# Two-group encoder step on one core: the last layer norm applied with frames on partitions

## The diff under test

In sweep 3 of the last product TensorE now also transposes the tiles of X that sweeps 0 to 2 finished (nine blocks, behind the chunks that TAIL_BEHIND names), after ScalarE has multiplied them by the gain; ScalarE copies the transposed blocks to ZT. The last four tiles are transposed after the sums. The norm is then applied with frames on partitions: the inverse deviation is turned from a row into three columns by three small matmuls, and the remaining terms, minus mean times inverse deviation times gain, plus offset, are a product over two rows (TERMS by LN_ROWS) into PSUM, 12 blocks in fp32. One VectorE operation for each block multiplies the transposed block by its column and adds the product. The offset and gain rows are loaded by two small DMAs. The bridging matmuls after the sums stay, and two more are added.

```diff
+    XG = SQX[:, 4:8, :]
+    TERMS = RELU[0:2, 0, :]
+    LN_ROWS = RAW[0:2, (CHUNKS - 4) % SLOTS, :]
+    TOKENS = ((0, P), (P, P), (TP, TS))
+    CORRECTION_BANKS = (2, 3, 7)
...
     TensorE
+        TAIL_BEHIND = {0: (0, 1), 1: (2, 3), 2: (4, 5), 4: (6,), 5: (7,), 6: (8,)}
+        def tail_tile(n):
+            q, t = n // 3, n % 3
+            at, rows = TOKENS[t]
+            pe.wait_ge(sem("tail_g"), q + 1)
+            if n >= 2:
+                pe.wait_ge(sem("tail_out"), n - 1)
+            for k in range(4):
+                last = nc.tensor.transpose(ps[0:rows, 6 + n % 2, k * P:(k + 1) * P],
+                                           X[:, 4 * q + k, at:at + rows], ID)
+            last.then_inc(sem("tail_T"), 1)
...
+                    if last == "ln12":
+                        for n in TAIL_BEHIND.get(j, ()):
+                            tail_tile(n)
...
+        last_quad()
+        keep_clock(2)
+        pe.wait_ge(sem("tail_rs"), 1)
+        for t, (at, rows) in enumerate(TOKENS):
+            last = nc.tensor.matmul(ps[0:rows, 5, t:t + 1], RS[0:1, at:at + rows], ID[0:1, 0:1], start=True, stop=True)
+        last.then_inc(sem("rs_cols"), 1)
+        pe.wait_ge(sem("tail_rs"), 2)
+        pe.wait_ge(sem("ln_rows"), 32)
         for n in range(12):
             t, q = n // 4, n % 4
-            pe.wait_ge(*reached("ln12_x", 4 * q + 4))
-            for k in range(4):
-                last = nc.tensor.transpose(ps[0:rows, n % 4, k * P:(k + 1) * P],
-                                           X[:, 4 * q + k, t * P:t * P + rows], ID)
+            if n >= 3:
+                pe.wait_ge(sem("y_out"), n - 2)
+            nc.tensor.matmul(ps[0:rows, CORRECTION_BANKS[n % 3], :], TERMS[:, at:at + rows],
+                             LN_ROWS[:, q * 512:(q + 1) * 512], start=True, stop=True).then_inc(sem("correction"), 1)
...
     ScalarE
+            def scaled_quad(q):
+                act.wait_ge(chunk_split, PHASES[name] + (20, 20, 28)[q])
+                act.wait_ge(*reached(f"{ln}_sq", q + 1))
+                for k in range(4 * q, 4 * q + 4):
+                    last = A(X[:, k, :], X[:, k, :], ACT.Copy, scale=LNG(l, s, k))
+                last.then_inc(sem("tail_g"), 1)
...
-        last_affine("ln12", 1, 2)
+        for t, (_, n) in enumerate(TOKENS):
+            act.wait_ge(sem("tail_T"), 10 + t)
+            A(ZTL[0:n, t, :], ps[0:n, (0, 1, 6)[t], :], ACT.Copy).then_inc(sem("tail_out"), 1)
...
     VectorE
-        spread("ln12", (0, 4), (4, 8))
-        scaled("ln12", 0, 0, 4)
-        scaled("ln12", 1, 4, 8)
-        for n in (2, 3):
-            centre("ln12", n, 4 * n, 4 * n + 4)
-            scaled("ln12", n, 4 * n, 4 * n + 4)
...
+        V.reciprocal(RS[:, :], RS[:, :]).then_inc(sem("tail_rs"), 1)
+        dve.wait_ge(sem("tail_rs"), 1)
+        V.scalar_tensor_tensor(out=TERMS[0:1, :], in0=ps[0:1, 4, 0:T], scalar=-1.0, in1=RS[0:1, :], op0=ALU.mult,
+                               op1=ALU.mult).then_inc(sem("tail_rs"), 1)
+        dve.wait_ge(sem("rs_cols"), 1)
+        for t, (_, rows) in enumerate(TOKENS):
+            ins = V.tensor_copy(RS_COLS[0:rows, t:t + 1], ps[0:rows, 5, t:t + 1])
+        chain(ins)
+        for n in range(12):
...
+            dve.wait_ge(sem("correction"), n + 1)
+            V.scalar_tensor_tensor(out=YST[0:rows, t, q * 512:(q + 1) * 512],
+                                   in0=ZTL[0:rows, t, :] if q == 3 else ZT[0:rows, t, q, :],
+                                   scalar=RS_COLS[0:rows, t:t + 1], in1=ps[0:rows, CORRECTION_BANKS[n % 3], :],
+                                   op0=ALU.mult, op1=ALU.add).then_inc(sem("y_out"), 1)
```

More of the change, by code:

```diff
@@ L169, in build @@
     SPN = sb("SPN", [P, D], lay["XL"] + 9 * KB)
-    YST = area("YST", [P, 3, D], 18432)
+    YST = area("YST", [P, 3, D], 0)
+    ZT = area("ZT", [P, 3, 3, 512], Y_AT + NK * TW * 4)
+    ZTL = area("ZTL", [P, 3, 512], 24 * KB)
     ps = nc.alloc_psum_tensor("ps", [P, 8, 512], f32)
@@ L235, in build @@
     CHUNKS = c
+    XG = SQX[:, 4:8, :]
+    TERMS = RELU[0:2, 0, :]
+    RS_COLS = SMALL[:, 376:379]
+    LN_ROWS = RAW[0:2, (CHUNKS - 4) % SLOTS, :]
+    TOKENS = ((0, P), (P, P), (TP, TS))
+    CORRECTION_BANKS = (2, 3, 7)
     load_sem = [sem(f"chunk_loaded{s}") for s in range(SLOTS)]
@@ L342, in _ @@
                 down(f"{dn}{l}", kt_view(a["mlp_down"][l])[:, 32 * half:32 * half + 32, :])
+        sp.wait_ge(chunk_used, CHUNKS - 3)
+        for n, w in enumerate((a["ln_g"], a["ln_b"])):
+            sp.dma_start(LN_ROWS[n:n + 1, :], w[1, 2:3, :]).then_inc(sem("ln_rows"), 16)
     GATHERED = {PHASES["kpe"]: 2} | {PHASES["uq"] + n: 4 for n in range(4)}
@@ L519, in keep_clock, with last_quad @@
                 nc.tensor.matmul(ps[:, 7, :], ID, CST[:, C_COS:C_COS + 512], start=True, stop=True)
+        TAIL_BEHIND = {0: (0, 1), 1: (2, 3), 2: (4, 5), 4: (6,), 5: (7,), 6: (8,)}
[9 more added lines that the diff above has]
+            last.then_inc(sem("tail_T"), 1)
+        def last_quad():
+            pe.wait_ge(sem("tail_g"), 5)
+            pe.wait_ge(sem("tail_out"), 9)
+            for t, (at, rows) in enumerate(TOKENS):
+                for k in range(4):
+                    last = nc.tensor.transpose(ps[0:rows, (0, 1, 6)[t], k * P:(k + 1) * P], XG[:, k, at:at + rows], ID)
+                last.then_inc(sem("tail_T"), 1)
         def down_body(name, up, i, shift=None, last=None):
@@ L933, in _ @@
         mlp(1)
+        last_quad()
+        keep_clock(2)
+        pe.wait_ge(sem("tail_rs"), 1)
+        for t, (at, rows) in enumerate(TOKENS):
+            last = nc.tensor.matmul(ps[0:rows, 5, t:t + 1], RS[0:1, at:at + rows], ID[0:1, 0:1], start=True, stop=True)
+        last.then_inc(sem("rs_cols"), 1)
+        pe.wait_ge(sem("tail_rs"), 2)
+        pe.wait_ge(sem("ln_rows"), 32)
         for n in range(12):
             t, q = n // 4, n % 4
-            rows = 128 if t < 2 else 32
-            pe.wait_ge(*reached("ln12_x", 4 * q + 4))
-            if n >= 4:
-                pe.wait_ge(sem(f"y_out{n % 2}"), n // 2 - 1)
-            for k in range(4):
-                last = nc.tensor.transpose(ps[0:rows, n % 4, k * P:(k + 1) * P],
-                                           X[:, 4 * q + k, t * P:t * P + rows], ID)
-            last.then_inc(sem("yT"), 1)
+            at, rows = TOKENS[t]
+            if n >= 3:
+                pe.wait_ge(sem("y_out"), n - 2)
+            nc.tensor.matmul(ps[0:rows, CORRECTION_BANKS[n % 3], :], TERMS[:, at:at + rows],
+                             LN_ROWS[:, q * 512:(q + 1) * 512], start=True, stop=True).then_inc(sem("correction"), 1)
     @block.scalar
@@ L1165, in statistics, with tail_tiles @@
         def statistics(name, ln, l, s):
-            sq = SQ_OF[ln]
+            sq, final = SQ_OF[ln], ln == "ln12"
+            def scaled_quad(q):
[4 more added lines that the diff above has]
+                last.then_inc(sem("tail_g"), 1)
+            def tail_tiles(ns):
+                for n in ns:
+                    q, t = n // 3, n % 3
+                    rows = TOKENS[t][1]
+                    act.wait_ge(sem("tail_T"), n + 1)
+                    A(ZT[0:rows, t, q, :], ps[0:rows, 6 + n % 2, :], ACT.Copy).then_inc(sem("tail_out"), 1)
             act.wait_ge(*reached(f"{ln}_stat", 1))
@@ L1176, in statistics @@
                 A(sq[:, 4 * q:4 * q + 4, :], X[:, 4 * q:4 * q + 4, :], ACT.Square).then_inc(sem(f"{ln}_sq"), 1)
+                if final and q == 1:
+                    scaled_quad(0)
+                    scaled_quad(1)
+            if final:
+                tail_tiles(range(4))
+                scaled_quad(2)
+                tail_tiles((4, 5))
             act.wait_ge(*reached(f"{name}_out0", 4))
             A(sq[:, 12:14, :], X[:, 12:14, :], ACT.Square).then_inc(sem(f"{ln}_sq"), 1)
+            if final:
+                for k in (12, 13):
+                    last = A(XG[:, k - 12, :], X[:, k, :], ACT.Copy, scale=LNG(l, s, k))
+                last.then_inc(sem("tail_g"), 1)
+                tail_tiles((6, 7, 8))
             act.wait_ge(*reached(f"{name}_out1", 4))
             A(sq[:, 14, :], X[:, 14, :], ACT.Square).then_inc(sem(f"{ln}_sq"), 1)
+            if final:
+                A(XG[:, 2, :], X[:, 14, :], ACT.Copy, scale=LNG(l, s, 14))
             act.wait_ge(*reached(f"{name}_out1", 5))
             A(sq[:, 15, :], X[:, 15, :], ACT.Square).then_inc(sem(f"{ln}_sq"), 1)
+            if final:
+                A(XG[:, 3, :], X[:, 15, :], ACT.Copy, scale=LNG(l, s, 15)).then_inc(sem("tail_g"), 1)
             act.wait_ge(*reached(f"{ln}_stat", 3))
@@ L1254, in affine @@
                 A(PXH[:, k0:k1, 0:T], X[:, k0:k1, :], ACT.Copy).then_inc(sem(f"{ln}_high"), 1)
[L1256 to L1260, removed]
         def cross_attention(l):
@@ L1409, in _ @@
         mlp(1)
-        last_affine("ln12", 1, 2)
[L1411 to L1421, removed]
+        for t, (_, n) in enumerate(TOKENS):
+            act.wait_ge(sem("tail_T"), 10 + t)
```

(31 more changed lines are left out.)

## What the kernel has to compute

```python
def layer_norm(x, g, b):
    mu = jnp.mean(x, -1, keepdims=True)
    var = jnp.mean(jnp.square(x - mu), -1, keepdims=True)
    return (x - mu) * lax.rsqrt(var + LN_EPS) * g + b

# trunk, the end of layer l = 1
x = layer_norm(DN_ALPHA * x + sq_relu_mlp(x, W['mlp_up'][l], W['mlp_down'][l]),
               W['ln_g'][l, 2], W['ln_b'][l, 2])
return x, ...            # y_prompt (1, 256, 2048), y_sample (1, 32, 2048): frames by features
```

## Where the time went without the edit

| | us |
|---|---|
| median of three runs | 3015.74 |
| the profiled execution, its own time | 3013.86 |
| its span in the trace | 3011.8 |
| TensorE matmul busy | 2939.6 (98%) |
| VectorE busy | 2047.8 (68%) |
| ScalarE busy | 468.8 (16%) |
| mean granted TensorE clock | 0.989 of full speed |

### Profiler output for the unedited kernel

The page is one execution under the profiler, slowest core; times in us unless marked ns, Lnnn a source line. Parts: engine busy times, 40 slices in busy tenths (PEclk is TensorE's granted clock), DMA queues, the critical chain, the costliest instruction groups (busy, mean ns, idle before and its releaser), DMA issues.

```text
span 3011.8 us, 46982 instructions
## 1 busy us (share of the span) xinstructions
PE 2939.6 (98%) x20292; PEld 2818.7 (94%) x20292; DVE 2047.8 (68%) x1744; ACT 468.8 (16%) x937; POOL 44.9 (1%) x51
## 2 busy tenths in 40 slices
PE   8999999899989999999999999989999999999998
PEld 7788899799969999999999997988999999999997
DVE  6666666669737887555776666855987655676665
ACT  1100003321131221000111004222122000111001
POOL 0000000100000000000000000000000000000000
PEclk9999999999999999999999999999999999999999
DMA  7566665335535555555555553543555555555552
GB/s 280 189 212 219 211 190 141 103 112 163 160 124 155 167 162 160 166 167 160 162 166 168 161 162 110 159 153 133 159 166 167 162 162 165 164 160 164 168 167 89
DMA packets 433682, 490.07 MB, mean 163 GB/s; under 512 B 16865, under 2 KB 388343, under 8 KB 432439
## 3 DMA queue, kind: packets, MB, share of 16 engines
q1 hardware_dynamic: 422448, 455.11, 48.6%
q0 software_dynamic: 4576, 18.74, 1.8%
q10 hardware_dynamic: 6548, 14.60, 1.3%
HBM read 477.02 MB, written 11.40 MB: 162 GB/s over the span
## 4 chain that ended last, share of the span: by engine, by line
PE 95%; DVE 3%; ACT 1%; DMA 1%; issue 0%; ACTq 0%; SPq 0%; DVEq 0%
PE ps L246 26%; PE ps L245 26%; PE ps L244 26%; PE ps L423 4%; PE ps L424 4%; PE ps L425 4%; PE ps L772 1%; PE ps L796 1%; DMA RAW<-in_xa_wk 0%; PE ps L754 0%; PE ps L889 0%; DVE WL L1526 0%; PE ps L891 0%; PE ps L890 0%; PE ps L908 0%
## 5 line engine op out<-in xcount | busy, mean ns | idle before, releaser
L1526 DVE TENSOR_TENSOR WL<-RAW,WH 128x2048 fp32r<-128x2048 f32 x432 | 988.7, 2289 | 14.8
L244 PE MATMUL ps<-YH,WH 128*128 128x290 f32 x2560 | 760.9, 297 | 5.0 <-DVE X L1741 2.7
L245 PE MATMUL ps<-YL,WH 128*128 128x290 f32 x2560 | 758.8, 296 | 0.0
L246 PE MATMUL ps<-YH,WL 128*128 128x290 f32 x2560 | 757.5, 296 | 0.0
L1524 DVE CAST WH<-RAW 128x2048 fp32r<-128x2048 f32 x432 | 530.6, 1228 | 176.3 <-DMA RAW<-in_xa_wk 50.0
L246 PE MATMUL ps<-HH,WL 128*128 128x288 f32 x2048 | 604.7, 295 | 0.0
L245 PE MATMUL ps<-HL,WH 128*128 128x288 f32 x2048 | 604.6, 295 | 0.0
L244 PE MATMUL ps<-HH,WH 128*128 128x288 f32 x2048 | 603.5, 295 | 0.0
L244 PEld LDWEIGHTS ps<-YH,WH 128*128 128x128 f32 x2560 | 484.5, 189 | 6.0 <-issue 5.9
L246 PEld LDWEIGHTS ps<-YH,WL 128*128 128x128 f32 x2560 | 484.1, 189 | 0.0
L245 PEld LDWEIGHTS ps<-YL,WH 128*128 128x128 f32 x2560 | 483.8, 189 | 0.2
(11 more groups left out here) (332 smaller groups left out, 2217.6 us busy)
## 6 DMA issues: line engine op xcount, KB each, us to landing
RAW<-in_mlp_up SPq DMA_DIRECT2D x128, 1024.0 KB, 5.6
RAW<-in_mlp_down SPq DMA_DIRECT2D x128, 1024.0 KB, 5.3
RAW<-in_xa_wv SPq DMA_DIRECT2D x32, 1024.0 KB, 5.3
RAW<-in_xa_wq SPq DMA_DIRECT2D x32, 1024.0 KB, 5.4
RAW<-in_xa_wo SPq DMA_DIRECT2D x32, 1024.0 KB, 5.4
RAW<-in_xa_wk SPq DMA_DIRECT2D x31, 1024.0 KB, 6.1
RAW<-in_w_in SPq DMA_DIRECT2D x22, 1024.0 KB, 5.3
RAW<-in_w_out SPq DMA_DIRECT2D x16, 1024.0 KB, 5.3
```

The source lines that it names most:

```text
L244: nc.tensor.matmul(out, wh, xh, start=start, stop=False)
L245: nc.tensor.matmul(out, wh, xl, start=False, stop=False)
L246: return nc.tensor.matmul(out, wl, xh, start=False, stop=stop)
L1526: V.tensor_tensor(WL[:, s, 0:n], RAW[:, s, 0:n], WH[:, s, 0:n].bitcast(f32), ALU.subtract).then_inc(chunk_split, 1)
```

## Timing with the edit

About level: a run takes 0.24% more time than it did.

The changed kernel takes 3021.12 us (median of 20 runs, 3018.18 to 3024.68), the kernel before 3014.26 us (20 runs, 3011.40 to 3018.15). The ratio is 1.0024, with a 95% interval of 1.0018 to 1.0030: slower by 6.9 us, a quarter of a per cent. The profiled execution of the changed kernel took 3018.68 us, with a span of 3016.7 us.

The account below looks back on a forecast made before the run. TensorE was taken to bound the kernel, its matmuls being 95% of the chain. Plus 6 us in sweep 3 and minus 3.3 us behind the last product gave +2.7 us, 3018.4 us, between 3012.5 and 3022.

Parts of the forecast that it names:

- the side that was named: Whole kernel: claimed slightly slower than before, by 2.7 us, a tenth of a per cent.
- the class that had been given 0.15: Whole kernel: slower than before by over 0.2%, chance 0.15.
- both terms of the sum: Added transposes in sweep 3 cost 6 us; the work after the last product gets 3.3 us shorter.
- the stretch behind the product: From the last product to the end: last block finished 2.6 us sooner, end after it 0.7 us shorter, gaining 3.3 us.
- the price of the corrections: After the last product: 12 fp32 products of 512 columns cost 0.9 us each like the bridging matmuls, 10.5 us together.
- The fall of the clock: Behind the sums: TensorE's clock falls to 1.2 of 2.4 GHz, the 12 corrections take twice as long, about 3028.5 us.
- The sweep was charged 6 us: Sweep 3: 36 added transposes cost 6 us, all on the path; 36 took 5.59 us before.
- The stores: Kernel end: two large stores leave before the last block finishes, so the end after it is 0.7 us shorter than 4.3.

## Looking back

### Why the prediction was right in its range and wrong in its sum

The forecast was 3018.4 us with 3012.5 to 3022, most likely within 0.2% of the kernel before. The time of 3021.12 us lies in that range, and on the side that was named, but at 0.24% (0.18 to 0.30%) it most likely belongs to the class that had been given 0.15. The forecast change was +2.7 us and the measured one 6.9, and both terms of the sum were off, the one for the stretch behind the product in sign. That the time still falls inside the range is in part luck: the forecast started from the median of three executions, 3015.74 us, and 20 executions of the same kernel have 3014.26. The measured change on the forecast's own start would give 3022.6 us, above the range.

**The main cause of the measured slowdown is TensorE's granted clock, which falls to its lower level (0.50 of full speed, 1.2 GHz) during the 12 corrections, the products over two rows that supply the remaining terms of the norm.** It costs 7.8 us: with the corrections run over 128 rows, 126 of them with zero weights (and ones as their moving data, the operand that streams through), the same 24 instructions took 10.68 us in place of 18.54 us, and the kernel took 3013.32 us, 0.9999 of before (0.9990 to 1.0009). Without the fall the change is neutral: what it saves behind the product pays for its transposes in the sweep.

- *The stretch behind the product was forecast to gain 3.3 us.* It lost 3.67 us. The mechanism was read right up to the corrections: VectorE early, TensorE the chain through 12 transposes and the bridging, the first correction 7.8 us after the sums (measured 7.2). The step that failed is the price of the corrections, 0.9 us each and 10.5 us together. It was taken from the bridging matmuls, products that only keep TensorE busy, and these run over 128 rows; the two-row products held it for three corrections and took 1.71 us each for the other nine, 18.54 us in all. With 128 rows they measured 10.68 us, and the stretch gained 4.2 us (23.5 us against 27.7), so the term was right for full clock.
- *The fall of the clock was named as the strongest way to a slowdown*, at 3028.5 us. It happened, and it alone makes the difference between neutral and slower. It was priced at some 10 us, for all 12 corrections at half the clock (the forecast and 10.5 us would be 3028.9); it cost 7.8, since the clock fell after the third. The rest of the distance to 3028.5 is the start of 3015.74, the sweep and the stretch behind the product, each put too high. Its chance was put too low: a clear slowdown by any way had 0.15, while the evidence for a full clock came from a stretch of 128-row work.
- *The sweep was charged 6 us for 36 transposes.* It cost 3.92 us; with these transposes alone added to the kernel before, the same stretch grew by the same 3.92 us, and the kernel was at 1.0012 of before (1.0003 to 1.0021). That transposes in a TensorE-bound sweep are paid in full was right; the size was off. It came from the 36 transposes that end the kernel before, which took 5.59 us, and these had run at a granted clock of 0.50 in their first 2.2 us and at a mean of 0.88 later; the busy times don't show that. In the sweep, at full clock, one costs 0.109 us.
- *The stores.* The end came 3.0 us after the last VectorE operation (3013.69 to 3016.7), in place of 4.3 before; 3.6 had been forecast.

The sum with measured terms: +3.92 us in the sweep, -4.16 us behind the product at full clock, +7.83 us for the fallen clock, which is +7.6 us; the medians differ by 6.9 us.

The bridging matmuls behave as the fall suggests. With the two added ones taken out, the kernel was at 1.0014 of before (1.0005 to 1.0024): the corrections started 1.7 us sooner and two more of them ran before the clock fell, so the stretch was 3.25 us shorter in its trace, and the median 2.8 us lower (3018.36 us). The added bridging only cost time.

### What to carry to other kernels

Before a duration is carried from one place to another, read the granted clock of both: 36 transposes cost 0.109 us each in the full-clock sweep and 0.155 us each at the end of the kernel before, and the same 512 columns cost twice as much once the clock had fallen. A matmul over two rows was no matmul at a discount here: at full clock it took 0.86 us for 512 columns, as one over 128 rows did, and a run of 12 of them let the clock fall. Where such a run lies on the path, try filling the unused rows with zero weights. Here that cost nothing on the path: GpSimd, idle otherwise, wrote the moving data in 1.80 us during the sweep, and VectorE the zeros in 0.30 us while TensorE was busy with the bridging. Whether moving data other than ones would hold the clock as well was not run.

### What the runs showed of the hardware

- TensorE's clock fell while the engine never paused. With fp32 products over 2 rows and 512 columns, back to back, the granted clock went from 1.00 to 0.50 some 2.5 us after the first (4.1 us with no bridging ahead), and it stayed at 0.50 for the remaining 16 us; TensorE was busy for 15.85 of the 16 us between 2997 and 3013, up to the end of the last correction. With 128 rows and the same columns, and ones as the added moving data, it stayed at 1.00 throughout. The Trainium skill, page "TensorE: Matmul & The Clock Gate", section "Part 1: The HAM clock gate", says that the gate follows how busy the engine has recently been, and its section "Why this matters for your kernels" advises against long idle gaps between bursts of matmuls. The traces here agree for idleness (in the kernel before, the engine went idle at 2989.4 and the clock fell after 2993.4), but the two-row run had no such gap. Going by idleness alone the clock would have held; it fell, and the measurement decides.
- The Trainium skill, page "TensorE: Matmul & The Clock Gate", section "Why this matters for your kernels", says that a single matmul over 32 rows takes the same time as one over 128. The traces agree for two rows at full clock: the first three corrections took 0.86 us each, and 12 over 128 rows ran one every 0.86 us as well. The other nine, at half the clock, took 1.71 us each.
- In the kernel before, the clock had been at 0.50 from about 2994 to about 3004 us, and came back to 1.00 only in the run of 36 dense transposes from 3001.2 on. So the end of that kernel was itself paying for a low clock, which the mean of 0.989 over the kernel doesn't show.
